# Five V jobs of each head placed between its score units, and the first head's norm tiles spread between its jobs

## The edit

Jobs 0 to 14 (`NPRE`) stay ahead of the units: all K and Q and the first three V jobs. The V jobs 3 to 7 are issued after units 8, 22, 36, 48 and 62, in three banks. The PV product waits for the V group that it reads. In head 0, norm tiles follow each job, up to a count that grows by 5 tiles in two jobs, where a bunch stood before each K job. The assumed cost of a norm tile goes from 0.6 to 2.2. GpSimd's casts of the recurrence state (`T_CA`) stand two slots later in its order. The next head's V weights are loaded after unit 64.

```diff
-T_CA = 23
+T_CA = 25
-C_N = 0.6
+C_N = 2.2
...
-    JOBS = [("k", 0), ("v", 0), ("k", 1), ("v", 1), ("q", 0), ("k", 2), ("v", 2), ("k", 3), ("q", 1), ("v", 3),
-            ("k", 4), ("v", 4), ("k", 5), ("q", 2), ("v", 5), ("k", 6), ("k", 7), ("q", 3), ("v", 6), ("v", 7)]
+    JOBS = [("k", 0), ("v", 0), ("k", 1), ("q", 0), ("k", 2), ("k", 3), ("q", 1), ("k", 4), ("k", 5), ("q", 2),
+            ("k", 6), ("k", 7), ("q", 3), ("v", 1), ("v", 2), ("v", 3), ("v", 4), ("v", 5), ("v", 6), ("v", 7)]
+    NPRE = 15
+    V_AFTER = {8: 15, 22: 16, 36: 17, 48: 18, 62: 19}
...
-        for x_, (kind, i_) in enumerate(JOBS):
+        for x_, (kind, i_) in enumerate(JOBS[:NPRE]):
             ITEMS.append((h_, kind, x_))
-            if h_ == 0 and x_ + 1 < 20 and JOBS[x_ + 1][0] == "k":
-                while tiles < 4 * JOBS[x_ + 1][1] + 4 + LAG:
-                    ITEMS.append((0, "n", tiles))
-                    tiles += 1
+            while h_ == 0 and tiles < min(32 + LAG, 4 + LAG + 5 * x_ // 2 + 3):
+                ITEMS.append((0, "n", tiles))
+                tiles += 1
         for u_ in range(72):
             ITEMS.append((h_, "u", u_))
+            if u_ in V_AFTER:
+                ITEMS.append((h_, "v", V_AFTER[u_]))
...
-            if x_ >= 3:
+            if 3 <= x_ < NPRE:
                 FOUR.add(users[-1])
...
             if ui == 0:
-                pe.wait_ge(S["v_out"], 8 * h + 8)
+                pe.wait_ge(S["v_out"], 8 * h + 3)
                 pe.wait_ge(S["g_gm"], h + 1)
+            elif s_ >= 3 and n == 2 * s_:
+                pe.wait_ge(S["v_out"], 8 * h + s_ + 1)
...
-                if x == 19:
+                if x == NPRE - 1:
                     gates(h)
...
-                if x == 2 and h + 1 < H:
+                if x == 64 and h + 1 < H:
                     pool.wait_ge(S["v_mm"], 8 * h + 8)
                     pool.dma_start(out=Wv, in_=w_cols(C_AV, h + 1)).then_inc(S["wv_in"], 16)
```

More of the change, by code:

```diff
@@ L310, in build_program @@
     for h_ in range(H):
-        for x_, (kind, i_) in enumerate(JOBS):
+        for x_, (kind, i_) in enumerate(JOBS[:NPRE]):
             ITEMS.append((h_, kind, x_))
-            if h_ == 0 and x_ + 1 < 20 and JOBS[x_ + 1][0] == "k":
-                while tiles < 4 * JOBS[x_ + 1][1] + 4 + LAG:
-                    ITEMS.append((0, "n", tiles))
-                    tiles += 1
+            while h_ == 0 and tiles < min(32 + LAG, 4 + LAG + 5 * x_ // 2 + 3):
+                ITEMS.append((0, "n", tiles))
+                tiles += 1
+            if h_ == 0 and x_ + 1 < NPRE and JOBS[x_ + 1][0] == "k":
+                assert tiles >= 4 * JOBS[x_ + 1][1] + 4 + LAG
         for u_ in range(72):
             ITEMS.append((h_, "u", u_))
+            if u_ in V_AFTER:
+                ITEMS.append((h_, "v", V_AFTER[u_]))
     NORM_END = ITEMS.index((0, "n", 31 + LAG)) + 1
@@ L747, in act_attn @@
                     act.activation(out=sq3[n % 2], in_=PS[bank][:], func=AF.Square).then_inc(S["kq_sq"], 1)
-                if x == 16:
+                if x == 13:
                     act.wait_ge(S["bt_in"], 16 * (h + 1))
@@ L1078, in pool_attn @@
             elif kind == "u":
-                if x == 2 and h + 1 < H:
+                if x == 64 and h + 1 < H:
                     pool.wait_ge(S["v_mm"], 8 * h + 8)
                     pool.dma_start(out=Wv, in_=w_cols(C_AV, h + 1)).then_inc(S["wv_in"], 16)
-                if x == 2 and h == 7:
+                if x == 64 and h == 7:
                     pool.wait_ge(S["v_mm"], 64)
                     pool.dma_start(out=W4["g0"][0], in_=w_cols(C_GL, 0)).then_inc(S["g0_in0"], 16)
-            elif x == 17:
+            elif x == 13:
                 pool.wait_ge(S["kq_mm"], 12 * h + 12)
```

## The program it belongs to

```python
h = rmsnorm(x, attn_norm_g)
hq, hf, hi, hg, aq, ak, av, gl = split(h @ w_in)
y_hg = hgrn2_mix(hq, hf, hi, hg, lb, out_gain) @ w_branch_hg      # gated linear recurrence
qh, kh = rmsnorm(aq), rmsnorm(ak)                                 # per head, 8 heads of 128
att = moba_attention(qh, kh, av, rel_bias_table)                  # own block + top 3 past blocks of 256
y_at = att @ w_branch_attn
x = x + (sigmoid(gl0) * y_hg + sigmoid(gl1) * y_at) @ w_out
h2 = rmsnorm(x, ffn_norm_g)
x = x + (silu(h2 @ w_ffn_gate) * (h2 @ w_ffn_up)) @ w_ffn_down
```

## The kernel as it stood

| | us |
|---|---|
| median of 3 executions | 1946.35 |
| lowest, highest | 1945.66, 2144.72 |
| the profiled execution's own time | 1945.61 |
| its span, slowest of 8 cores | 1944.1 |
| its cores | 1935.2 to 1944.1, granted clock 0.981 to 0.984 |

### Profiler output for the unedited kernel

One profiled execution on the slowest core, in us unless ns is written; L12 is line 12 of the kernel. 1 busy time (PEld: TensorE's weight loads), 2 busy tenths in 40 slices (PEclk: granted clock), 3 DMA queues, 4 the chain that ended last, 5 costly groups with the idle time before them and its releaser, 6 DMA issues.

```text
span 1944.1 us, 44887 instructions; the slowest of 8 cores (1935.2 to 1944.1 us)
## 1 busy us (share of the span) xinstructions
PE 1780.4 (92%) x15053; PEld 1132.3 (58%) x15232; DVE 1095.1 (56%) x2476; ACT 1035.6 (53%) x2012; POOL 442.8 (23%) x662
## 2 busy tenths in 40 slices
PE   4668998998999989989989998999998999999999
PEld 3446767767767777677677674444444444444444
DVE  3557868868778678587687693111155333333111
ACT  5777878778778778687777783111143111111000
POOL 4332312323223223132223222332231111110000
PEclk9789999999999999999999998999999999999999
DMA  9212303212113023032122225332196774430333
GB/s 249 98 55 58 68 5 69 55 21 73 34 37 89 2 55 71 2 70 56 20 64 44 34 65 85 44 43 24 21 245 167 93 85 51 44 33 12 109 111 106
DMA packets 138685, 129.66 MB, mean 67 GB/s; under 512 B 70528, under 2 KB 111584, under 8 KB 138464
## 3 DMA queue, kind: packets, MB, share of 16 engines
q0 software_dynamic: 79472, 42.48, 17.1%
q1 hardware_dynamic: 58992, 84.30, 14.6%
HBM read 152.19 MB, written 17.02 MB: 87 GB/s over the span
## 4 chain that ended last, share of the span: by engine, by line
PE 66%; DVE 13%; issue 9%; ACT 5%; DMA 4%; POOL 2%; DVEq 1%; SPq 0%; ACTq 0%; POOLq 0%
PE ps L1431 8%; PE ps L1412 8%; PE ps L1407 8%; PE ps L466 5%; PE ps L491 5%; PE ps L604 4%; PE ps L658 3%; PE ps L1234 3%; PE ps L1230 3%; PE ps L1243 3%; PE ps L1238 3%; DVE arena L892 3%; PE ps L544 2%; PE ps L472 2%; DMA hT<-x_seq 2%
## 5 line engine op out<-in xcount | busy, mean ns | idle before, releaser
L734 ACT ACTIVATE arena<-ps 128x512 bf16<-128x512 f32 (+1 forms) x560 | 307.5, 590 | 53.4 <-PE ps L519 41.8
L544 PE MATMUL ps<-arena 128*128 128x129 bf16 x2240 | 218.5, 221 | 15.4 <-DVE arena L892 12.7
L544 PEld LDWEIGHTS ps<-arena 128*128 128x128 bf16 x2240 | 166.6, 98 | 42.8 <-issue 28.4
L1441 ACT ACTIVATE arena<-ps 128x512 f32<-128x512 f32 x88 | 52.4, 597 | 247.5 <-PE ps L1407 247.5
L515 PE MATMUL ps<-arena 128*128 128x256 bf16 x576 | 155.9, 272 | 25.4 <-ACT arena L734 9.6
L1102 POOL TENSOR_SCALAR arena<-arena 128x128 bf16<-128x128 f32 x256 | 108.7, 443 | 293.0 <-DVE arena L989 250.0
L892 DVE TENSOR_TENSOR arena<-arena 128x1024 bf16<-128x1024 bf16 x216 | 165.2, 766 | 18.0 <-DMA arena<-mask_d 10.8
L1407 PE MATMUL ps<-hT,arena 128*128 128x512 bf16 x692 | 166.6, 381 | 4.0 <-DVE ohgT L1452 3.3
L1412 PE MATMUL ps<-hT,arena 128*128 128x512 bf16 x688 | 164.8, 379 | 0.8
L1107 POOL TENSOR_TENSOR arena<-arena 128x512 f32<-128x512 f32 x64 | 96.2, 1503 | 240.5 <-DVE arena L1008 240.5
L1448 DVE SCALAR_TENSOR_TENSOR arena<-arena,ps 128x512 f32<-128x512 f32 x88 | 60.5, 688 | 153.6 <-ACT arena L1441 153.6
(11 more groups left out here) (187 smaller groups left out, 3485.9 us busy)
## 6 DMA issues: line engine op xcount, KB each, us to landing
arena<-mask_d SPq DMA_DIRECT2D x216, 128.0 KB, 3.1
arena<-w_in POOLq DMA_DIRECT2D x72, 256.0 KB, 5.7
attT<-x_seq SPq DMA_DIRECT2D x16, 512.0 KB, 5.0
ohgT<-x_seq SPq DMA_DIRECT2D x16, 512.0 KB, 5.4
hT<-x_seq SPq DMA_DIRECT2D x16, 512.0 KB, 10.4
out<-hT SPq DMA_DIRECT2D x16, 512.0 KB, 9.3
hT<-out SPq DMA_DIRECT2D x32, 256.0 KB, 3.1
out<-hT SPq DMA_DIRECT2D x32, 256.0 KB, 2.4
```

The lines of the kernel that those rows point to most:

```text
L544: mm = pe.matmul(O[:, qi * 130:qi * 130 + 129], P[:, c:c + 128], Vaug[:, 2 * n + r_, 0:129], start=(n == 0 and r_ == 0 and qi == 0), stop= ...
L734: act.activation(out=PT[u % 6][:, 0:w], in_=PS[RB[("u", u)]][:, 0:w], func=AF.Exp).then_inc(S["a_exp"], 1)
```

## Timing with the edit

About level: a run takes 0.47% less time than it did.

| | us |
|---|---|
| median after, 5 runs (1934.35 to 1939.33) | 1936.51 |
| median before, beside it | 1946.35 |
| ratio after/before, 95% interval | 0.9953 [0.9939, 0.9967] |
| span of the profiled execution, before and after | 1944.1 and 1934.6 |

The kernel is 10 us faster, a quarter of what was forecast.

What follows compares the result with a forecast made beforehand. The prediction took TensorE to bound the part that the change touches. From 1946 us it took 32 for the moved V jobs and 10 for the first head, about 1904; it predicted 1905 us, range 1880 to 1938.

Steps and rivals of the forecast that it cites:

- the first term: Among score units: five V jobs a head (9.75 us) move into TensorE's gaps; 4 us times 8 heads, 32 us.
- The correction for moved recurrence work: Among score units: nearly one more recurrence step moves along, taking VectorE and ScalarE; only half the gaps filled, 4 us.
- The strongest rival of the prediction: Unit stretch: VectorE and ScalarE set the pace, lengthening it some 3 us a head net; 1970 us; over 2% slower 0.04.
- The second term: First head, 60 to 200 us: spread norm tiles let jobs cover them and V jobs leave; 10 of 35 idle us.
- five V jobs leave the ScalarE-bound stretch: First head's norm stage: V jobs moved out of where ScalarE bounds; counted within the 10 us, no size of its own.

## Afterwards

### Why the prediction was wrong

**The main cause.** The measured 10 us come from the spread norm tiles of the first head, and none from moving the V jobs. With the V jobs moved and the tiles left in bunches the kernel took 1947.73 us, ratio to the kernel before 1.0001 [0.9980, 1.0022]; the full change, which differs from it by the spreading and keeps every later item in its slot, took 1936.51, ratio 0.9953. Spreading the tiles alone, in ones and twos over the same jobs and with every later item in its old slot, took the kernel to 1930.02 us, ratio 0.9911 [0.9895, 0.9926].

**The step that failed** was the first term: that V jobs leave a stretch where TensorE is full (9.86 of 10 us busy) for one with 9 us of gaps a head, and so save 4 us a head, 32 us. It saved nothing: from one head's gate products (which TensorE does once a head, between the jobs and the score units) to the next head's, a head took 134.3 us before and 134.3 after. TensorE was busy among the K and Q jobs because of the V jobs, not limited by them. Each K or Q job starts a chain of square, sum over partitions, logarithm, exponential and norm product on three engines, and the V jobs ran in part in its shadow. With seven eighths of the matmuls of five V jobs a head taken away there (7.8 us of TensorE's busy time by the trace), a head got only 2.9 us shorter; the last two V jobs ahead of the gate products cost nothing at all in one head that was read closely (6.41 us from the first of them to the gate products, 6.40 with an eighth of their work). Among the units the same cut saved 4.2 us a head. So V jobs were covered by over 60% in their old place and by nearly half in the new one. The cut in the old place also laid bare a wait: the gate products' wait for the norm products rose from 4.1 to 20.8 us over 8 heads, 2.1 us a head. The changed order keeps two whole V jobs there, and with its moved V jobs cut the wait is 6.8 us. Read along that order, a head goes from 134.3 us to 130.1 when the five jobs' work is gone from among the jobs, and back to 134.3 when it stands among the units: about 4.2 us freed and 4.2 paid, where the prediction took the jobs' full 9.75 us out of the first stretch. (Its 137 us for a head are 134.3 in the trace; nothing hangs on that.)

The trace of the changed kernel shows the trade too: in the second head the shorter job stretch's idle time rose from 1.6 to 3.9 us, and the unit stretch's fell only from 9.3 to 8.1. The Trainium skill, page "Perfetto Trace Analysis", section "Identifying the Most-Contended Engine", says that the busy share of matmuls is not a good measure of how close TensorE is to roofline, and names the busy share of its weight loads as one to use instead. Here the trace agrees: by matmuls the second head's job stretch before is the fuller one, 97% (58.76 of 60.40 us) against 88% among its units, but by weight loads the two are alike, 69% (41.80 of 60.40 us) and 71% (53.23 of 74.70), and work taken away at 97% returned little over a third of its time.

**The correction for moved recurrence work** (half of the gaps left unfilled because nearly one more recurrence step a head stands among the units) isn't borne out as the brake, though it isn't excluded. The table moved 0.7 of a step. With it moved back by a lower assumed cost of a unit, which shifts most other items too, a head took 136.6 us and the kernel 1952.97. The strongest rival of the prediction, that VectorE and ScalarE would make the unit stretch longer than the job stretch shrinks by 3 us a head, held in direction in the second head (14.4 us longer against 11.4 shorter), but not over the seven, which came out even.

**The second term**, 10 us from spreading the norm tiles, was right for its reason and nearly in size. Up to the first gate products, on core 0, the spreading of the change alone gained 10.0 us and the even one 12.4 (7.4 and 14.8 as means over the eight cores). Before, bunches of tiles filled ScalarE while TensorE waited, at a granted clock of 0.76 from 60 to 120 us, which is between its two levels of 1.2 and 2.4 GHz. After, ScalarE did 54.25 instead of 43.57 us of work there, and the clock was 0.89; with the even spreading TensorE did 45.98 instead of 40.30 us of work, and the clock was 0.91. The gain itself is idle time, as the prediction had it: with the even spreading TensorE's busy time up to the gate products fell only from 95.24 to 94.36 us, and its idle time from 39.1 to 28.4. The Trainium skill, page "TensorE: Matmul & The Clock Gate", section "What's actually happening", says that TensorE is throttled by default and that activity releases it. The trace agrees over the stretch up to the first gate products: with less idle time in it the mean clock was 0.88 in the changed kernel and 0.90 with the even spreading, against 0.83. Not every window rose; from 120 to 200 us the changed kernel had 0.91 against 0.95.

**Deferred isn't saved.** The prediction counted "five V jobs leave the ScalarE-bound stretch" toward the 10 us. They left it: with the V jobs moved alone the stretch up to the first gate products was 8.7 us shorter on core 0, 4.5 as a mean over the cores. But the last head's five came back at the end: 94.3 instead of 84.5 us from the last gate products to the merge. Nothing of it stays.

**Not seen at all**: the order against the recurrence has a price of its own. The change's spreading used alone ended the norm stage five items earlier, which sets later items back by up to 18 slots; the seven heads behind took 946.4 instead of 940.4 us and the kernel stood at 1.0008 [0.9985, 1.0032]. The two halves of the change, each worth nothing in total, so gave 0.5% together: beside the moved V jobs the spreading shifts no later slot, and the first head's gain stays. GpSimd's two-slot delay has no part in it (1935.73 us without it). The missed time, then: 32 us predicted and 0 found for the V jobs. That 1936.5 us still lies inside the range of 1880 to 1938 says nothing for this term, as the upper end is about what the norm tiles give alone.

### What to carry to other kernels

An engine at 97% busy isn't thereby the limit: before moving filler work away from a stretch, cut its work to an eighth in place and see how much of its time comes back. Look also at what the cut lays bare: here a wait of 2.1 us a head appeared that the new order doesn't have, so 2.9 us came back where the move freed about 4.2. Where two streams share in-order engines, give a stage a new order in such a way that all items behind it keep their slots, or an unrelated shift can hide the gain. Work that is put off to the next round of a loop comes out again behind the last round.

### What the runs showed of the hardware

Nothing of the chip itself was unexpected but the size of one effect: a single number in the order table (the assumed cost of a unit, 0.41 for 0.7), with the same instructions on every engine, placed in another order, changed a head from 134.3 to 136.6 us and the kernel from 1936.5 to 1953.0 us, over one and a half times the gain of the whole change.
